# Attention stage of a hybrid decoder trunk on one core: the first two exponents of each head issued earlier on ScalarE, and the cache's key and value pages loaded alternately

**Trace summary.** The page is one execution under the profiler, slowest core; times in us unless marked ns, Lnnn a source line. Parts: engine busy times, 40 slices in busy tenths (PEclk is TensorE's granted clock), DMA queues, the critical chain, the costliest instruction groups (busy, mean ns, idle before and its releaser), DMA issues.

```text
span 2904.4 us, 42218 instructions
## 1 busy us (share of the span) xinstructions
PE 2776.9 (96%) x16931; PEld 2501.7 (86%) x16931; DVE 1328.7 (46%) x2130; ACT 552.0 (19%) x861; POOL 883.8 (30%) x490
## 2 busy tenths in 40 slices
PE   5999979999999999999999999999899999999998
PEld 3899954446899999999998999954899999999998
DVE  3215766664364343434446214156454443534445
ACT  4200013333140101010102323134141000010100
POOL 2322245552232333232333232200323333243330
PEclk9999989999999999999999999999999999999999
DMA  7411167775413223223111223141311111111111
GB/s 314 120 41 43 55 221 232 238 236 171 149 37 109 95 66 111 67 97 110 53 44 66 74 66 98 48 148 55 119 37 51 44 43 51 36 51 43 51 43 59
DMA packets 208122, 275.34 MB, mean 95 GB/s; under 512 B 10742, under 2 KB 152713, under 8 KB 201068
## 3 DMA queue, kind: packets, MB, share of 16 engines
q1 hardware_dynamic: 204812, 255.89, 27.2%
q10 hardware_dynamic: 3024, 16.88, 1.5%
q0 software_dynamic: 144, 0.52, 0.0%
HBM read 245.24 MB, written 28.04 MB: 94 GB/s over the span
## 4 chain that ended last, share of the span: by engine, by line
PE 90%; DVE 5%; ACT 2%; issue 2%; DMA 1%; SPq 0%; ACTq 0%; DVEq 0%
PE ps L863 69%; PE ps L881 4%; PE ps L1161 3%; PE ps L849 3%; PE ps L1005 1%; PE ps L1186 1%; DVE xT L1872 1%; PE ps L1094 1%; PE ps L1313 1%; PE ps L1121 1%; PE ps L1302 1%; PE ps L912 1%; PE ps L1341 1%; PE ps L1146 1%; PE ps L1320 1%
## 5 line engine op out<-in xcount | busy, mean ns | idle before, releaser
L764 POOL CAST whi<-stage 128x1024 fp32r<-128x1024 f32 x194 | 206.9, 1066 | 1776.7 <-PE ps L863 1299.0
L863 PE MATMUL ps<-hh,whi 128*128 128x344 f32 x2832 | 608.6, 323 | 5.8 <-issue 2.1
L863 PE MATMUL ps<-hl,whi 128*128 128x344 f32 x2832 | 602.2, 321 | 0.0
L863 PE MATMUL ps<-hh,wlo 128*128 128x344 f32 x2832 | 598.4, 320 | 0.0
L765 POOL TENSOR_TENSOR wlo<-stage,whi 128x1024 fp32r<-128x1024 f32 x194 | 518.5, 2673 | 15.5
L863 PEld LDWEIGHTS ps<-hh,whi 128*128 128x128 f32 x2832 | 475.2, 188 | 26.5 <-issue 26.4
L863 PEld LDWEIGHTS ps<-hl,whi 128*128 128x128 f32 x2832 | 480.2, 189 | 0.0
L863 PEld LDWEIGHTS ps<-hh,wlo 128*128 128x128 f32 x2832 | 472.5, 188 | 0.0
L863 PE MATMUL ps<-hid_hi,whi 128*128 128x344 f32 x1536 | 330.8, 324 | 10.7 <-DVE xT L1872 10.7
L863 PE MATMUL ps<-hid_lo,whi 128*128 128x344 f32 x1536 | 326.2, 320 | 0.0
L863 PE MATMUL ps<-hid_hi,wlo 128*128 128x344 f32 x1536 | 324.7, 319 | 0.0
(11 more groups left out here) (342 smaller groups left out, 2572.6 us busy)
## 6 DMA issues: line engine op xcount, KB each, us to landing
stage<-in_w_ff_dram SPq DMA_DIRECT2D x128, 512.0 KB, 3.8
kpages<-in_cache_k_dram SPq DMA_DIRECT2D x128, 256.0 KB, 2.9
vpages<-in_cache_v_dram SPq DMA_DIRECT2D x128, 256.0 KB, 3.8
ada_late<-in_w_ada_dram SPq DMA_DIRECT2D x32, 1024.0 KB, 5.6
stage<-in_w_in_even_dram SPq DMA_DIRECT2D x25, 512.0 KB, 3.9
stage<-in_w_in_odd_dram SPq DMA_DIRECT2D x25, 512.0 KB, 3.8
xstore<-xT ACTq DMA_DIRECT2D x2, 4128.0 KB, 12.6
xT<-xstore SPq DMA_DIRECT2D x2, 4128.0 KB, 13.4
```

Source lines behind the costliest of these rows:

```text
L764: link(pool.tensor_copy(whi[:, u.c % 4, :], stage[:, u.c % 2, :]))
L863: last = pe.matmul(ps[:, 3 * t.par + c, 0:CH], w, x[:, c * CH:(c + 1) * CH], start=(k == 0 and q == 0), stop=(k == n - 1 and q == 2))
```

**Old kernel.**

- time, median of 3 runs: 2907.4 us (2905.97 to 2909.75)
- profiled execution: its time / its span: 2906.09 us / 2904.4 us
- PE, DVE, ACT, POOL busy over the span: 96%, 46%, 19%, 30%
- stretch 515 to 550 us, inside the attention: busy PE / DVE / ACT / POOL: 32.18 / 24.05 / 13.08 / 13.98 us of 35
- the same stretch: granted TensorE clock, DMA share, traffic: 0.95, 0.72, 234 GB/s
- key page (256 KB): median from issue to landing: 2.9 us
- GpSimd product of one key slot (L786), mean: 2.39 us

**Computes.**

```python
def fox_attend(q, k, v, f_q, f_k, q_pos, k_pos):
    s = jnp.einsum('bqhd,bkhd->bhqk', q, k, preferred_element_type=jnp.float32)
    s = s + jnp.swapaxes(f_q, 1, 2)[..., :, None] - jnp.swapaxes(f_k, 1, 2)[..., None, :]
    s = jnp.where(k_pos[None, :] <= q_pos[:, None], s, -1e30)
    p = jax.nn.softmax(s, axis=-1)
    return jnp.einsum('bhqk,bkhd->bqhd', p.astype(v.dtype), v)

# even_mixer(h, ...), once for the prompt (past is None), once for the samples
    if past is None:
        o = fox_prompt(q, k, v, jnp.cumsum(logf, axis=1))     # fox_attend in blocks of 128 queries
    else:
        k_past, v_past, lf_past = past                         # gathered by the page table
        k_all = jnp.concatenate([k_past.astype(k.dtype), k], axis=1)
        v_all = jnp.concatenate([v_past.astype(v.dtype), v], axis=1)
        f_all = jnp.cumsum(jnp.concatenate([lf_past.astype(jnp.float32), logf], axis=1), axis=1)
        o = fox_attend(q, k_all, v_all, f_all[:, P:], f_all, P + jnp.arange(L), jnp.arange(P + L))
    y = jnp.concatenate([y_a, o.reshape(B, L, D_FOX)], axis=-1) @ w_out
```

**Patch.** ScalarE's order within a step: the exponent of piece 0 now comes before the previous head's denominator and the two copies of the next head's keys, instead of after them; the exponent of piece 1 now comes before the two copies of the next head's queries, instead of after them. The queue's order within a step: the eight key slots and the eight value slots are issued in turn, one key slot and one value slot, instead of all the keys and then all the values. Which slot waits for what is as before, and so are the operations.

```diff
@@ on the load queue (SyncE)
             for h in range(NH - 1):
                 if h + 2 < NS:
                     load_query(h + 2)
-                for n in range(8 * (h + 1) + KSLOTS, min(8 * (h + 2) + KSLOTS, 8 * NS)):
-                    load_keys(n)
-                for j in range(8):
-                    load_values(h + 1, j)
+                for i, n in enumerate(range(8 * (h + 1) + KSLOTS, 8 * (h + 2) + KSLOTS)):
+                    if n < 8 * NS:
+                        load_keys(n)
+                    load_values(h + 1, i)
@@ head(h) on ScalarE
                 more = g < NH
                 for c in range(2):
                     shift_kept(h, c)
+                exponent(h, 0)
                 if h:
                     denominator(h - 1, 1)
                 if more:
                     keys_kept(g, 0)
                     keys_kept(g, 1)
-                exponent(h, 0)
+                exponent(h, 1)
                 if more:
                     queries_kept(g, 0)
                     queries_kept(g, 1)
-                for p in range(1, NP):
+                for p in range(2, NP):
                     exponent(h, p)
                     if p == 4:
                         sequence_weights(h)
```

**Predicted.** TensorE, busy 32 of every 35 us, was taken to bound the attention stage. Seven steps at 2.82 us give 19.7 us, taken as 19.5, with nothing from the alternate loads: 2888 us, range 2883 to 2898.

**After the run.** New time over old: 0.9887, so faster.

The changed kernel takes 2874.34 us (2873.45 to 2877.97, four runs) against 2907.78 us; the ratio is 0.9887 with a 95% interval of 0.9874 to 0.99, or 33.4 us less. A second set of runs, beside another set of the kernel before, gave 2873.27 us, ratio 0.988 (0.9863 to 0.9896). The forecast was 2888 us, 2883 to 2898: right in direction, and short by 13.7 us.

A forecast was written before the change was run, and what follows sets the result against it.

The forecast's parts named there:

- both waits would go: Attention, seven steps that prepare a next head: TensorE's 14 waits for an exponent, 22.7 us in all, can be won.
- 2.82 us a step: Attention, two waits of step 3: first product about 1.4 us earlier, second gains 1.43 us; times 7 is 19.7 us.
- the moved exponents add nothing to the path: ScalarE in attention: each exponent, 0.60 us, goes into time spent only waiting for TensorE; VectorE's next sum has slack.
- an upper bound: Attention: the gain of 19.7 us is at most the 22.7 us that TensorE waits for exponents.
- the alternate order should give or cost nothing: Load queue: first key slot ready at 528.4 at the latest, VectorE wants it at 528.76; no gain or cost.
- The strongest way to a slower end: First key slot some 5 us late in seven steps, stalling VectorE and TensorE: 35 us lost against 19.5 won, 2923 us.

**Why the forecast had the direction and missed the size.**

**The main cause.** The attention runs as eight steps, one for each head of the prompt, and seven of them (0 to 6) also prepare the next head. TensorE set the pace in them, and in each of the seven it waited twice for an exponent that ScalarE, working in order, had put behind copies for the next head: 22.7 us in 14 waits. With the exponents ahead these waits are gone. A step at full clock fell from 36.66 to 33.17 us, 3.49 us, which is 24.4 us over seven steps. Five steps of the kernel before (1, 2, 3, 5 and 6) were longer still, by 5.5 us together, because TensorE fell to half clock behind the waits. After the change these five exceed 33.17 us by 1.1 us together, so 4.4 us more are gone. Step 7 gave 0.6. That makes 29.4 us of the attention's 286.91 in the profiled executions; the median of the kernel fell by 33.4 us. The other 4 us are not located; the profiled execution of before was 1.7 us faster and that of after 3.6 us slower than the medians.

**What the order of the loads did for it.** Some 9 to 12 us of the gain were seen only with the loads alternate as well. With the exponents moved and the loads left alone the kernel took 2885.27 us (four runs, 2873.85 to 2889.05), with both parts 2874.34 us, and 2873.27 us in a second set. Eight runs with both parts lie between 2869.28 and 2877.97 us, so one of the four is as fast, and the 95% intervals of the ratios overlap a little (0.9888 to 0.9943 against 0.9874 to 0.99).

**Right: where the time lay, and that both waits would go.** The prediction took TensorE's waits for the exponents as what could be won, and in the attention of the kernel after no matmul waits for an exponent.

**Too small, and the step that failed first: the term "2.82 us a step".** The prediction read the two waits of step 3, 1.39 and 1.43 us, and took their sum times seven, 19.7 us, for the gain. It measured 3.49 us a step. In step 3 TensorE ran at half clock between the two waits, and its slowed transposes and scores filled part of the second. Rows of the kernel before, in stretches of 1 us through step 3 (granted clock third from the end):

```profile
534.00:535.00 1.00, 0.93 (x2) 0.41 (x3) 0.00 (x0) 0.00 (x0) 0.00 (x0) 0.87 1.00 371
535.00:536.00 1.00, 1.00 (x5) 0.63 (x4) 0.00 (x0) 0.00 (x0) 0.00 (x0) 0.50 0.79 254
...
537.00:538.00 1.00, 0.94 (x4) 0.45 (x3) 0.66 (x1) 1.00 (x2) 0.00 (x0) 0.50 0.92 352
538.00:539.00 1.00, 0.00 (x0) 0.00 (x0) 0.69 (x1) 0.97 (x3) 0.00 (x0) 0.92 1.02 264
```

The engine stood still for 1.39 us, and from 535 to 538 it had 0.50, which is 1.2 GHz of 2.4. In step 4, at full clock throughout, the second wait was 2.19 us (timeline):

```profile
571.43 1.10 PE L1161 MATMUL ps<-PT,Vp 128*128 128x512 f32 x2 [1.39 <-ACT PT L1598]
576.02 1.10 PE L1161 MATMUL ps<-PT,Vp 128*128 128x512 f32 x2 [2.19 <-ACT PT L1598]
```

TensorE's idle time in that step was 3.58 us, the sum of the two. After the change 0.29 us of it are left, and the matmuls took 0.20 us less: 3.58 - 0.29 + 0.20 = 3.49 us. The 0.29 us answer the prediction's claim that the moved exponents add nothing to the path. TensorE now waits in each step for the lower part of the next head's queries, seven times, 2.1 us in all. There was no such wait before, and none with the first exponent moved alone. The wait list had shown a longest wait of 2.2 us, and the total of 22.7 us that the prediction called an upper bound was none: it counts idle time only, not the slowed work beside it.

**Missing: the clock.** The prediction had no term for it. Steps 1, 2, 3, 5 and 6 of the kernel before were 0.7 to 1.6 us longer than step 4, 5.5 us in all. Step 0 was 0.7 us longer too, from a half clock at its start, and the change left that as it was. That the waits are the cause in the five steps was shown by filling them: with 23 spare transposes in each of the seven steps, and the exponents as late as before, steps 1 to 6 all ran at clock 1.00 in 36.65 us, and the kernel took 2899.71 us, ratio 0.9972 (0.9962 to 0.9982). With only the first exponent moved, the wait of 2.19 us was left, and the clock still fell in every other step (36.64 against 35.03 us); the kernel took 2894.61 us. The Trainium skill, "TensorE: Matmul & The Clock Gate", section "What's actually happening", says that the array's clock is gated by how busy it has been of late. The traces agree in direction (0.50 behind the waits, 1.00 with them filled or gone); that it fell behind waits of 1.39 to 2.19 us is what the runs here show, and not in every step.

**Incomplete: "the alternate order should give or cost nothing".** Alone, it does give nothing: 2908.25 us, ratio 0.9998 (0.9988 to 1.0008). The prediction looked only at whether the keys come in time, which they did. It left out what the arrival of the keys does to GpSimd, and GpSimd to VectorE. In the old order the key slots came in one block, and GpSimd multiplied five to seven of them back to back, and ten in step 0 once the exponents had moved. VectorE operations that lay beside such products and read two SBUF operands, and small `tensor_scalar` operations from SBUF to SBUF, took up to a whole product of 2.36 us instead of 0.2 to 0.4. With the exponents moved and the old queue, an operation of 0.30 us took 7.98, TensorE waited 5.30 us for it, and step 0 took 40.96 us instead of 33.90. Three further steps were about 1.1 us longer; in each an operation of 0.2 us took 2.37, and 0.7 of the 1.1 us stand right behind it. Holding GpSimd back until that first operation was over brought step 0 to 33.7 us with the old queue, but put the same run onto others, 2.3 to 2.6 us each, and the kernel took 2893.0 us. Value slots between the key slots leave gaps, mostly of 0.2 to 2 us, between the products from step 1 on; VectorE gets in, no held operation takes more than 2.0 us, and the steps are 33.2 to 33.9 us. The old kernel had such holds too (1.7 to 2.3 us), but no matmul in its steps waited for one, which is why the new order was worth nothing there. The Trainium skill, "GPSIMD Engine Reference", section "8. Key points", says that GpSimd shares its SBUF interfaces with VectorE and contends with VectorE instructions in a 2-port mode or with two SBUF inputs. The trace agrees for those with two SBUF inputs, and sums and maxima over one SBUF operand keep their time through the same runs (1.20 us for 1024 columns, 0.38 for 136). In which mode the held `tensor_scalar` operations ran no trace here shows.

So two things were missing with opposite signs: about 10 us more gain from the waits and the clock, and about 10 us of loss that the old order of the loads would have kept. With the exponents alone the kernel took 2885.27 us, which lies inside the forecast range of 2883 to 2898, and its being there is luck.

**The strongest way to a slower end**, the first key slot 5 us late in every step because it now stands behind a value slot, did not come. The prediction had added up that the slot is multiplied at most 8.3 us after the second use of the values, 0.36 us before VectorE wants it. In step 3 after it was 8.0 us (507.69 to 515.7), and VectorE summed it at 517.12 without a wait, 1.4 us to spare. The second use of the values in the kernel after (timeline):

```profile
507.69 1.07 PE L1186 MATMUL ps<-vpages,PBx 128*32 128x512 f32 x8
```

**Open:** how often the hold of 7.98 us comes. One profiled execution shows it. The runs of that kernel spread from 2873.85 to 2889.05 us, as they would if it came in some of them, but no other of them has a trace. Why VectorE got in after one product elsewhere and only after the fourth here is not shown either, nor why the clock held in step 4 of the kernel before, behind the same two waits of 1.39 and 2.19 us that it did not hold behind in steps 5 and 6.

**What to carry to other kernels.**

Take the size of a wait from a repetition that ran at full clock: where half-clocked work overlapped the wait here, it read 1.43 us instead of 2.19 and the busy time 1.5 us too long, and taking the waits away gained both. On an engine that works in order, move the short operation that the critical engine needs ahead of the copies that only the next round needs. And ask of a new order of loads not only whether the data come in time, but in what rhythm they start GpSimd: products in a row held VectorE's small operations with two SBUF operands, and that began to count once the critical engine's own waits were gone.

**What the runs showed of the hardware.**

- Waits of 1.39 and 1.43 to 2.19 us on TensorE were followed in five of seven steps by about 3 us at half clock, costing 0.7 to 1.6 us of a step of 37 us; in step 4 the same waits had none behind them. Filling the waits with 9 and 14 transposes, 2.5 us more busy time a step, kept clock 1.00 in steps 1 to 6 and made the kernel some 8 us faster.
- Beside GpSimd's products of 2.36 us a VectorE operation with two SBUF operands (128x136, 0.30 us alone; 128x8, 0.18) took 1.9 to 2.6 us in most cases, and once 7.98 us, until the fourth product had ended. An 8x8 `tensor_scalar` from SBUF to SBUF, 0.2 us alone, took up to 2.4.
- VectorE's reductions of one SBUF operand ran beside the same products in their usual time: 1.20 us for 1024 columns, 0.38 for 136.
